# A two-layer attention trunk: six buffers of transposed probabilities instead of three, and heads weighed in groups of four

## The chip, the cores and the metric

The kernel runs on one core of one Trainium2 chip. The metric is the device time of one execution in microseconds (us). TensorE (PE in the profile) multiplies matrices, VectorE (DVE), ScalarE (ACT) and GpSimd (POOL) do the rest, SyncE (SP) issues most of the loads. Each engine works through its own list of instructions in order, and semaphores make one engine wait for another.

## The reference

Two layers (DEPTH = 2) over 256 tokens of 1024 numbers. Only the attention of a layer is touched by the change:

```python
h = rms_norm(x, norm_mix[l])
qkv = (h @ w_in[l]).reshape(B, S, 3, N_HEADS_MIX, HEAD_DIM)   # 16 heads of 64
...
s = jnp.einsum('bqhd,bkhd->bhqk', qs, k) * scale              # scores of a head
p = jax.nn.softmax(jnp.where(mask, s, -jnp.inf), axis=-1)     # 256 x 256, causal
o = jnp.einsum('bhqk,bkhd->bqhd', p, v)                       # "weighing" the values
...
x = x + mix.reshape(B, S, MIX_WIDTH) @ w_out[l]
x = x + memory_cross_attention(...)
x = x + swiglu(rms_norm(x, norm_ffn[l]), w_gate_up[l], w_down[l])
```

Heads 0 to 3 combine two softmaxes each; heads 4 to 15 have one.

## The kernel before

Every large product is computed from a high and a low part of both factors, in three passes (high by high, high by low, low by high). ScalarE makes the high part of each loaded weight (`whi`, L605), VectorE the low part (`wlo`, L923).

**The order of the attention.** Each layer's first part is written as one loop over steps `g` = 0 to 101, and every engine has its own copy of that loop. In each step TensorE first does the small attention pieces that the tables name for that step, and then one "filler": four matrix products of 512 columns each (L1557) or, from step 93, two (L1628). The fillers of steps 0 to 71 are the projection to q, k and v, 72 to 83 the keys and values of the memory, 84 to 92 the first half of the output projection, 93 to 101 parts of its second half. The tables say at which step a piece stands: `S_AT[d]` the scores of a pair of softmaxes (L1686), `T_AT[m]` the transposes of head m's probabilities (three transposes, L1698; called T7 for head 7 below), `V_AT` the weighing of the values.

**Weighing.** Heads 0 to 3 are weighed one at a time (L1712 to L1714). Heads 4 to 15 go two at a time, `weigh_v_duo(m)` for heads m and m + 1 (L1734; called duo 4, duo 6 and so on): both heads lie side by side in the array, each in 64 of its columns, which the profile shows as 128*64. The transposes and the fillers use all 128*128, the scores 64 rows (64*128). The trace has two instructions for each product of this kind, so a duo is eight of them.

**The chain of one head.** Scores on TensorE; mask and maximum on VectorE (`mask_max`, L1170); exponentials on ScalarE (`exps`, L697); division by the sum on VectorE (`divide(m)`, L1211 and L1213); transposes on TensorE into PSUM bank 2; a copy of that bank on ScalarE (`probT_out(m)`, L706; called copy 7 below); weighing on TensorE. There is one PSUM bank for the transposes, so the transposes of head m wait for the copy of head m - 1:

```python
pe.wait_ge(divided.sem, divided.at(layer, m - DIFF + 1))
if m:
    pe.wait_ge(pT_out.sem, pT_out.at(layer, m))
```

Copies go to three buffers in turn (`probT[m % 3]`), so copy m waits until head m - 3 has been weighed.

**Around it on ScalarE and VectorE.** ScalarE's list in a step: the copies of projection results (`chunk_out`, `mkv_tile` L735), then `probT_out`, then `exps`, then `heads_hi` (L724), and in every sixth step a `split_hi` of a weight (L605, about 1.9 us). VectorE's list: `mask_max`, `divide`, `heads_lo`, and one step after each `split_hi` the matching `split_lo` (L923, about 2.3 us). `build_heads(0)` (L1664) transposes the finished heads 0 to 3 in step 79 and waits for `norm_heads` on GpSimd (L515).

Of the kernel before, what the change touches and what calls it, by code (L numbers as in the profile page):

```python
# [29 lines left out]
P = 128  # L30
# [4 lines left out]
ACT = mybir.ActivationFunctionType  # L35
# [3 lines left out]
SEQ = 256  # L39
DEPTH = 2  # L40
HD = 64
HEADS = 16
# [58 lines left out]
def trunk(nc, x, mem, w, gains, consts, out):  # L101
    with ExitStack() as ctx:
        def sb(name, shape, dt=F32):
            return ctx.enter_context(nc.sbuf_tensor(name, shape, dt))

        def signal(name, per_layer=1):
            return Signal(ctx.enter_context(nc.semaphore(name)), per_layer)
# [7 lines left out]
        mem_sb = sb("mem_sb", [P, T, D])  # L115
# [11 lines left out]
        sq = sb("sq", [P, T * D])  # L127
        prob = [sq[:, 512 * b:512 * b + 512] for b in range(4)]
        probT_all = sb("probT", [P, 3 * 384])
        probT = [probT_all[:, 384 * b:384 * b + 384] for b in range(3)]  # L130
        sqc = sb("sqc", [P, T, 512])
        kvm = sb("kvm", [P, T, 2 * MEM_W])
        kmT = sb("kmT", [P, 2, SEQ])
# [65 lines left out]
        ps = ctx.enter_context(nc.psum_tensor("ps", [P, 8, 512], F32))  # L199
# [77 lines left out]
        pT_out = signal("pT_out", HEADS)  # L277
        pv = signal("pv", HEADS)
# [176 lines left out]
        def _(pool):  # L455
# [37 lines left out]
            def split_lo(layer, u, n=2048):  # L493

                s = u % RING
                pool.wait_ge(hi_done[s].sem, hi_done[s].at(layer, fill(u) + 1))
                pool.tensor_tensor(wlo[s][:, 0:n], raw[s][:, 0:n], whi[s][:, 0:n].bitcast(F32), ALU.subtract)\  # L497
                    .then_inc(lo_done[s].sem, 1)
# [20 lines left out]
            for layer in range(DEPTH):  # L519
# [38 lines left out]

                for u in range(DVE_LO, U_MQ):
                    split_lo(layer, u)  # L560
# [18 lines left out]
        def _(act):  # L579
# [58 lines left out]
            for layer in range(DEPTH):  # L638
# [62 lines left out]

                def probT_out(m):
                    act.wait_ge(pT_ps.sem, pT_ps.at(layer, m + 1))
                    if m >= 3:
                        act.wait_ge(pv.sem, pv.at(layer, m - 2))
                    act.activation(probT[m % 3], ps[:, 2, 0:384], ACT.Copy).then_inc(pT_out.sem, 1)  # L706

                def square_sub():

# [28 lines left out]
                for g in range(6, LAST + 1):  # L738
# [10 lines left out]
                    for m in range(HEADS):  # L749
                        if g == T_AT[m]:  # L750
                            probT_out(m)
# [155 lines left out]
        def _(dve):  # L907
# [134 lines left out]
            for layer in range(DEPTH):  # L1042
# [195 lines left out]
                for g in range(6, LAST + 1):  # L1238
# [9 lines left out]
                    for e in range(4):  # L1248
                        if g == QKT_AT[e]:
                            qkT_out(e)  # L1250
                        if g == 12 * QK_CHUNKS[e] + 13:
                            reduce_squares(e)
                    if g == V_AT[DIFF - 1] + 1:
                        diff_out()
# [14 lines left out]
                    for e in range(3):  # L1269
                        if g == HB_AT[e]:  # L1270
                            heads_lo(e)
                    if g % 6 == 1 and g // 6 + 2 < DVE_LO:
                        split_lo(layer, g // 6 + 2)
# [194 lines left out]
        def _(pe):  # L1468
# [50 lines left out]
            for layer in range(DEPTH):  # L1519
# [169 lines left out]
                def transpose_p(m):  # L1689
                    n = 2 * m if m < DIFF else m + DIFF  # L1690
                    if m < DIFF:
                        pe.wait_ge(combined.sem, combined.at(layer, m + 1))
                    else:
# [3 lines that stand above are left out]
                    for b in range(3):  # L1697
                        ins = pe.transpose(ps[:, 2, b * P:(b + 1) * P], prob[n % 4][:, b * P:(b + 1) * P], ident)  # L1698
                    ins.then_inc(pT_ps.sem, 1)

                def weigh_v(m):
                    pe.wait_ge(pT_out.sem, pT_out.at(layer, m + 1))
                    if m == 0:

                        pe.wait_ge(qkT_act.sem, qkT_act.at(layer, 3 if V_CHUNKS[0] == 4 else 2))
                        pe.wait_ge(qkT_dve.sem, qkT_dve.at(layer, 3 if V_CHUNKS[0] == 4 else 2))
                    if m == 0:
                        pe.wait_ge(proj_out.sem, proj_out.at(layer, T * (V_CHUNKS[0] + 1)))
                    p = probT[m % 3]
                    bank, a = pv_place(m)  # L1710
                    v = qkv[:, :, 2 * D + m * HD:2 * D + (m + 1) * HD]
                    pe.matmul(ps[:, bank, a:a + HD], p[:, 0:P], v[:, 0, :], start=True, stop=True)  # L1712
                    pe.matmul(ps[:, bank + 1, a:a + HD], p[:, P:2 * P], v[:, 0, :], start=True, stop=False)
                    pe.matmul(ps[:, bank + 1, a:a + HD], p[:, 2 * P:3 * P], v[:, 1, :], start=False, stop=True)\  # L1714
                      .then_inc(pv.sem, 1)

                def weigh_v_duo(m):


                    pe.wait_ge(pT_out.sem, pT_out.at(layer, m + 2))  # L1720
                    if m == DIFF:

                        pe.wait_ge(o_read.sem, o_read.at(layer, 1))
                    if m == 8:
                        pe.wait_ge(proj_out.sem, proj_out.at(layer, T * (V_CHUNKS[1] + 1)))
                    if m == 12:

                        pe.wait_ge(nmax.sem, nmax.at(layer, NS))
                    bank, a = H_BANKS[m // 4], SEQ * (m // 2 % 2)
                    for key, first in ((0, 0), (1, P)):  # L1730
                        for i in range(2):
                            v = qkv[:, key, 2 * D + (m + i) * HD:2 * D + (m + i + 1) * HD]
                            p = probT[(m + i) % 3][:, 2 * P * key:2 * P * key + SEQ - first]
                            ins = pe.matmul(ps[i * HD:(i + 1) * HD, bank, a + first:a + SEQ], v, p,  # L1734
                                            start=key == 0, stop=key == 1)
                            if key == 1:
                                ins.then_inc(pv.sem, 1)

                for g in range(LAST + 1):
                    for n in range(2, 4):  # L1740
                        if layer == 0 and g == FIRST_AT[n - 2]:
                            build_x(0, X_MIX, FIRST_ORDER[n])
                    if layer and g == 3:
                        for q in range(2, 4):
                            build_x(layer, X_MIX, q)
                    for q in range(4):
                        if layer == 0 and g == MEM_AT[q]:
                            build_mem(q)
                    for m in range(DIFF):
                        if g == V_AT[m]:  # L1750
                            weigh_v(m)
                    for m in range(DIFF, HEADS, 2):
                        if g == V_AT[m + 1]:
                            weigh_v_duo(m)
                    for m in range(0, HEADS, 2):
                        if g == T_AT[m]:
                            transpose_p(m)
                    for d in range(DUOS):
                        if g == S_AT[d]:
                            if d == 0:  # L1760
                                pe.wait_ge(qkT_act.sem, qkT_act.at(layer, 2))
                                pe.wait_ge(qkT_dve.sem, qkT_dve.at(layer, 2))
                            if d == HALF_DUO:
                                pe.wait_ge(qkT_act.sem, qkT_act.at(layer, 4))
                                pe.wait_ge(qkT_dve.sem, qkT_dve.at(layer, 4))
                            score(d)
                    for m in range(1, HEADS, 2):
                        if g == T_AT[m]:
                            transpose_p(m)
                    for e in range(4):  # L1770
                        if g == QKT_AT[e]:
                            transpose_qk(e)
                    for e in range(N_BUILD):
                        if g == HB_AT[e]:
                            build_heads(e)
                    if g < FILLERS:
                        filler(g)
                    elif g < FILLERS + 3 * len(OUT1_EARLY):
                        (c, t), part = OUT1_EARLY[(g - FILLERS) // 3], (g - FILLERS) % 3
                        out1_half(c, t, part, 0)  # L1780
# [233 lines left out]
QKT_AT = (32, 43, 58, 72)  # L2014
COMBINE_AFTER = (4, 2, 4, 4)
S_AT = (45, 47, 55, 61, 67, 70, 73, 78, 83, 86)
T_AT = (54, 57, 64, 69, 71, 72, 76, 77, 79, 80, 84, 85, 87, 90, 91, 92)
V_AT = (64, 69, 69, 71, 77, 77, 79, 79, 83, 83, 88, 88, 92, 92, 97, 97)
V_CHUNKS = (4, 5)
SUMS = [(0, 0, 0), (0, 0, 1), (1, 0, 0), (1, 0, 1), (1, 1, 0), (2, 0, 0), (2, 0, 1), (2, 1, 0)]  # L2020
SUB_AT = 76
# [7 lines left out]
MEM_ROOT_AT = 40  # L2029
LAST = max(FILLERS + 3 * len(OUT1_EARLY) - 1, V_AT[-1])  # L2030

# [14 lines left out]


DVE_LO = U_MQ


HALF_DUO = DIFF + (8 - DIFF) // 2
# [2 lines left out]
def pv_place(m):  # L2054

    return (3, (m % 8) * HD) if m < 12 else (0, (m - 12) * HD)
# [114 lines left out]
```

## Time and profile before

| | |
|---|---|
| median of 3 runs | 700.59 us (700.29 to 700.87) |
| the profiled execution's own time | 700.66 us |
| its span (first to last instruction) | 698.9 us |
| TensorE busy | 688.2 us, 98% of the span |
| VectorE busy | 505.4 us, 72% |
| ScalarE busy | 393.4 us, 56% |
| GpSimd busy | 90.5 us, 13% |
| TensorE's clock granted | 9 tenths or more in all 40 slices |

The execution's own time is 1.8 us longer than its span. The attention of the first layer lies at about 55 to 135 us, that of the second 341.7 us later. A matmul record runs from the start to a modelled end, and consecutive records overlap; so TensorE counts as busy also while the next matmul waits, and what a piece costs is read from the distance between starts.

### The profile page before, as it was taken

Reading aid. Unit: us, or ns where it says so; the run is one execution under the profiler, and the core shown is the slowest. Engines: PE = TensorE matmul, PEld = TensorE weight load, DVE = VectorE, ACT = ScalarE, POOL = GpSimd, SP = SyncE. Lnnn points to the kernel's source line nnn. Section 1 sums busy time; section 2 is a strip of 40 time slices with the busy share of each in tenths; the row PEclk is TensorE's granted clock in tenths of the full one; section 3 lists DMA queues with packets and bytes.
Section 4 is the critical chain, followed back from the end, with each engine's and each line's share of the span. In section 5 each row is a group of like instructions: output and inputs, shape, how many; then the busy total and the mean of one; then the engine's idle time right before and its main releaser. Section 6 shows DMA issues by size and latency. Waiting matters only on the chain.

```text
span 698.9 us, 10774 instructions
## 1 busy us (share of the span) xinstructions
PE 688.2 (98%) x3782; PEld 571.1 (82%) x3782; DVE 505.4 (72%) x1015; ACT 393.4 (56%) x645; POOL 90.5 (13%) x88
## 2 busy tenths in 40 slices
PE   9999999999999999999999999999999999999998
PEld 7876776787988888888888778678798888888886
DVE  5899977585766666666679898875677666666665
ACT  6965776477444444444566658764774444444442
POOL 6131110218000000000032210202530000000000
PEclk9999999999999999999999999999999999999999
DMA  9944341245576666566556635213374666666641
GB/s 324 331 131 171 123 172 51 80 121 156 157 216 193 181 180 180 180 180 183 186 173 202 225 115 181 62 60 120 88 215 133 199 199 198 197 197 194 187 120 61
DMA packets 121249, 115.66 MB, mean 165 GB/s; under 512 B 2688, under 2 KB 95104, under 8 KB 121216
## 3 DMA queue, kind: packets, MB, share of 16 engines
q1 hardware_dynamic: 120640, 114.31, 52.5%
q10 hardware_dynamic: 576, 0.93, 0.4%
q8 instruction: 19, 0.31, 0.2%
q14 instruction: 14, 0.11, 0.1%
HBM read 114.17 MB, written 1.05 MB: 165 GB/s over the span
## 4 chain that ended last, share of the span: by engine, by line
PE 83%; DVE 9%; ACT 4%; DMA 1%; issue 1%; SPq 0%; POOL 0%; DVEq 0%; ACTq 0%
PE ps L1931 21%; PE ps L1557 15%; PE ps L1936 11%; PE ps L1975 6%; PE ps L1976 6%; PE ps L1977 6%; DVE wlo L923 3%; PE ps L1628 3%; PE ps L1956 3%; PE ps L1686 2%; PE ps L1504 2%; PE ps L1870 2%; PE ps L1698 2%; PE ps L1734 1%; PE ps L1477 1%; DMA raw<-in_w_in 1%
## 5 line engine op out<-in xcount | busy, mean ns | idle before, releaser
L923 DVE TENSOR_TENSOR wlo<-raw,whi 128x2048 fp32r<-128x2048 f32 (+1 forms) x95 | 211.9, 2247 | 41.6 <-ACT whi L605 39.2
L605 ACT ACTIVATE whi<-raw 128x2048 fp32r<-128x2048 f32 (+1 forms) x102 | 188.7, 1876 | 14.7 <-PE ps L1557 8.1
L1931 PE MATMUL ps<-both,whi 128*128 128x512 f32 x640 | 159.2, 391 | 0.0
L1931 PEld LDWEIGHTS ps<-both,whi 128*128 128x128 f32 x640 | 117.6, 188 | 22.7
L1557 PE MATMUL ps<-whi,both 128*128 128x512 f32 x384 | 99.4, 396 | 0.2 <-ACT both L617 0.2
L1936 PEld LDWEIGHTS ps<-both,wlo 128*128 128x128 f32 x640 | 87.3, 190 | 6.2
L861 ACT ACTIVATE qkv<-ps 128x512 f32<-128x512 f32 x42 | 25.2, 599 | 115.9 <-PE ps L1936 114.0
L1936 PE MATMUL ps<-both,wlo 128*128 128x256 f32 x640 | 89.2, 282 | 0.0
L1557 PEld LDWEIGHTS ps<-whi,both 128*128 128x128 f32 x384 | 70.5, 188 | 16.0 <-issue 1.7
L1975 PE MATMUL ps<-whi,ahi 128*128 128x512 f32 x176 | 69.1, 393 | 0.0
L1976 PE MATMUL ps<-wlo,ahi 128*128 128x512 f32 x176 | 69.0, 392 | 0.0
L1977 PE MATMUL ps<-whi,alo 128*128 128x512 f32 x176 | 68.5, 389 | 0.0
L1399 DVE TENSOR_TENSOR qkv<-ps,qkv 128x512 f32<-128x512 f32 x42 | 28.9, 688 | 47.1 <-ACT qkv L861 47.0
L497 POOL TENSOR_TENSOR wlo<-raw,whi 128x2048 fp32r<-128x2048 f32 x7 | 32.0, 4595 | 184.7 <-DVE wlo L1453 179.6
L869 ACT ACTIVATE qkv<-qkv 128x256 f32<-128x256 f32 x44 | 18.4, 418 | 63.0 <-DVE qkv L1404 63.0
L1557 PE MATMUL ps<-wlo,both 128*128 128x512 f32 x192 | 53.5, 401 | 0.1
L697 ACT ACTIVATE sq<-sq,nm 128x128 f32<-128x128 f32 x80 | 35.5, 449 | 19.4 <-DVE nm L1170 19.4
L1557 PEld LDWEIGHTS ps<-wlo,both 128*128 128x128 f32 x192 | 34.5, 188 | 9.9 <-issue 2.7
L617 ACT ACTIVATE both<-ps,starter 128x128 fp32r<-128x128 f32 x96 | 26.6, 379 | 24.7 <-PE ps L1477 24.7
L1977 PEld LDWEIGHTS ps<-whi,alo 128*128 128x128 f32 x176 | 33.1, 188 | 7.2
L1975 PEld LDWEIGHTS ps<-whi,ahi 128*128 128x128 f32 x176 | 33.2, 189 | 5.8
L1976 PEld LDWEIGHTS ps<-wlo,ahi 128*128 128x128 f32 x176 | 33.2, 189 | 5.2
(212 smaller groups left out, 910.0 us busy)
## 6 DMA issues: line engine op xcount, KB each, us to landing
raw<-in_w_gate_up SPq DMA_DIRECT2D x88, 512.0 KB, 5.0
raw<-in_w_in SPq DMA_DIRECT2D x23, 1024.0 KB, 5.4
raw<-in_w_down SPq DMA_DIRECT2D x22, 1024.0 KB, 4.9
raw<-in_w_out SPq DMA_DIRECT2D x8, 1024.0 KB, 5.1
raw<-in_w_mkv SPq DMA_DIRECT2D x4, 1024.0 KB, 5.3
raw<-in_w_mq SPq DMA_DIRECT2D x4, 512.0 KB, 3.4
raw<-in_w_mo SPq DMA_DIRECT2D x2, 1024.0 KB, 4.8
xs<-in_x SPq DMA_DIRECT2D x4, 256.0 KB, 5.4
```

Source lines behind the costliest of these rows:

```text
L497: pool.tensor_tensor(wlo[s][:, 0:n], raw[s][:, 0:n], whi[s][:, 0:n].bitcast(F32), ALU.subtract)\
L605: ins = act.activation(whi[s][:, cols], raw[s][:, cols], ACT.Copy)
L617: ins = act.activation(thi[:, c, tok], ps[:, X_BANKS[b][q], k * P:(k + 1) * P], ACT.Copy, scale=gain)
L697: ins = act.activation(prob[n % 4][:, a:b], prob[n % 4][:, a:b], ACT.Exp, bias=nm[:, n, t:t + 1], scale=-1.0, accum_out=zs[:, n, t:t + 1])
L923: ins = dve.tensor_tensor(wlo[s][:, cols], raw[s][:, cols], hi, ALU.subtract)
L1399: dve.tensor_tensor(gu[b], gu_banks(b, 0), small_gu[b], ALU.add).then_inc(gu_done.sem, 1)
L1557: ins = pe.matmul(ps[:, acc, :], x_part[:, k0 + k, t * P:(t + 1) * P], w_part[s][:, 512 * k:512 * k + 512], start=first and k == 0 and par ...
L1931: pe.matmul(ps[:, bank, :], whi[s][:, a:a + P], both[:, :, k, :], start=(k == 0), stop=False)
L1936: ins = pe.matmul(ps[:, bank, 0:256], wlo[s][:, a:a + P], thi[:, k, :], start=False, stop=(k == KC - 1))
L1975: pe.matmul(acc, ahi[b][:, tok], whi[s][:, a:a + 512], start=first, stop=False)
L1976: pe.matmul(acc, ahi[b][:, tok], wlo[s][:, a:a + 512], start=False, stop=False)
L1977: ins = pe.matmul(acc, alo[b][:, tok], whi[s][:, a:a + 512], start=False, stop=last)
```

## The change

Three more buffers for the transposed probabilities are taken from the memory that holds the loaded `mem` input (which nothing reads after step 22 of the first layer); copy m now goes to buffer m % 6 and waits for the weighing of head m - 6. The order in a step changes so that all transposes stand behind the scores. Of the tables, T10 and T11 move one step earlier (84, 85 to 83, 84), duo 4 moves from step 77 to 79, next to duo 6; duo 10 from 88 to 86, next to the last scores; duo 12 from 92 to 97, next to duo 14.

```diff
-        probT = [probT_all[:, 384 * b:384 * b + 384] for b in range(3)]
+        late_mem = mem_sb[:].rearrange("p t d -> p (t d)")
+        probT = [(probT_all if b < 3 else late_mem)[:, 384 * (b % 3):384 * (b % 3) + 384] for b in range(PT_BUFFERS)]
...
-                    if m >= 3:
-                        act.wait_ge(pv.sem, pv.at(layer, m - 2))
-                    act.activation(probT[m % 3], ps[:, 2, 0:384], ACT.Copy).then_inc(pT_out.sem, 1)
+                    if m >= PT_BUFFERS:
+                        act.wait_ge(pv.sem, pv.at(layer, m - PT_BUFFERS + 1))
+                    act.activation(probT[m % PT_BUFFERS], ps[:, 2, 0:384], ACT.Copy).then_inc(pT_out.sem, 1)
...
-                    for m in range(0, HEADS, 2):
-                        if g == T_AT[m]:
-                            transpose_p(m)
                     for d in range(DUOS):
                         if g == S_AT[d]:
...
-                    for m in range(1, HEADS, 2):
+                    for m in range(HEADS):
                         if g == T_AT[m]:
                             transpose_p(m)
...
-T_AT = (54, 57, 64, 69, 71, 72, 76, 77, 79, 80, 84, 85, 87, 90, 91, 92)
-V_AT = (64, 69, 69, 71, 77, 77, 79, 79, 83, 83, 88, 88, 92, 92, 97, 97)
+T_AT = (54, 57, 64, 69, 71, 72, 76, 77, 79, 80, 83, 84, 87, 90, 91, 92)
+V_AT = (64, 69, 69, 71, 79, 79, 79, 79, 83, 83, 86, 86, 97, 97, 97, 97)
...
+PT_BUFFERS = 6
```

No instruction is added or taken away; VectorE's, GpSimd's and SyncE's lists stay as they are. Three places of the changed order matter below.

TensorE, steps 76 to 79 before: T6, a filler, duo 4 and T7, a filler, scores, a filler, duo 6, T8 and the heads' transposes (each L1734 pair of rows is one duo).

```order
L1698 MATMUL ps<-starter,sq 128x128 x3
L1557 MATMUL ps<-wlo,mhi 128x512 x4
L1734 MATMUL ps<-probT,qkv 64x256 x2
L1734 MATMUL ps<-probT,qkv 64x128 x2
L1698 MATMUL ps<-starter,sq 128x128 x3
L1557 MATMUL ps<-whi,mlo 128x512 x4
L1686 MATMUL ps<-kT,qT 128x128 x2
L1686 MATMUL ps<-kT,qT 128x256 x2
L1557 MATMUL ps<-whi,mhi 128x512 x4
L1734 MATMUL ps<-probT,qkv 64x256 x2
L1734 MATMUL ps<-probT,qkv 64x128 x2
L1698 MATMUL ps<-starter,sq 128x128 x3
```

The same stretch of the change (its line numbers are one higher; mem_sb names the buffers 3 to 5):

```order
L1699 MATMUL ps<-starter,sq 128x128 x3
L1558 MATMUL ps<-wlo,mhi 128x512 x4
L1699 MATMUL ps<-starter,sq 128x128 x3
L1558 MATMUL ps<-whi,mlo 128x512 x4
L1687 MATMUL ps<-kT,qT 128x128 x2
L1687 MATMUL ps<-kT,qT 128x256 x2
L1558 MATMUL ps<-whi,mhi 128x512 x4
L1735 MATMUL ps<-mem_sb,qkv 64x256 x2
L1735 MATMUL ps<-mem_sb,qkv 64x128 x2
L1735 MATMUL ps<-probT,qkv 64x256 x2
L1735 MATMUL ps<-probT,qkv 64x128 x2
L1699 MATMUL ps<-starter,sq 128x128 x3
```

Duo 4 has left its place ahead of T7, which now follows the filler of step 76 directly, and stands ahead of duo 6.

ScalarE, steps 81 to 85 before: the copy of the memory's first tile and `heads_hi(1)`, the memory's second tile, copy 10, the exponentials of head 12, a `split_hi`, copy 11, and the exponentials of head 13.

```order
L735 ACTIVATE kvm<-ps,mem_r 128x512
L724 ACTIVATE hhi<-ps 128x512
L735 ACTIVATE kvm<-ps,mem_r 128x512
L706 ACTIVATE probT<-ps 128x384
L697 ACTIVATE sq,zs<-sq,nm 128x128
L697 ACTIVATE sq,zs<-sq,nm 128x256
L605 ACTIVATE whi<-raw 128x2048
L706 ACTIVATE probT<-ps 128x384
L697 ACTIVATE sq,zs<-sq,nm 128x128
```

The same in the change:

```order
L736 ACTIVATE kvm<-ps,mem_r 128x512
L725 ACTIVATE hhi<-ps 128x512
L707 ACTIVATE mem_sb<-ps 128x384
L736 ACTIVATE kvm<-ps,mem_r 128x512
L707 ACTIVATE mem_sb<-ps 128x384
L698 ACTIVATE sq,zs<-sq,nm 128x128
L698 ACTIVATE sq,zs<-sq,nm 128x256
L606 ACTIVATE whi<-raw 128x2048
L698 ACTIVATE sq,zs<-sq,nm 128x128
```

Copy 10 now stands ahead of the memory's second tile, and copy 11 ahead of the exponentials of head 12 and of the `split_hi`.

TensorE, steps 90 to 93 before: T13, T14, then duo 12 and T15, each followed by its filler.

```order
L1698 MATMUL ps<-starter,sq 128x128 x3
L1557 MATMUL ps<-whi,hhi 128x512 x4
L1698 MATMUL ps<-starter,sq 128x128 x3
L1557 MATMUL ps<-wlo,hhi 128x512 x4
L1734 MATMUL ps<-probT,qkv 64x256 x2
L1734 MATMUL ps<-probT,qkv 64x128 x2
L1698 MATMUL ps<-starter,sq 128x128 x3
L1557 MATMUL ps<-whi,hlo 128x512 x4
L1628 MATMUL ps<-whi,hhi 128x512 x2
```

The same in the change:

```order
L1699 MATMUL ps<-starter,sq 128x128 x3
L1558 MATMUL ps<-whi,hhi 128x512 x4
L1699 MATMUL ps<-starter,sq 128x128 x3
L1558 MATMUL ps<-wlo,hhi 128x512 x4
L1699 MATMUL ps<-starter,sq 128x128 x3
L1558 MATMUL ps<-whi,hlo 128x512 x4
L1629 MATMUL ps<-whi,hhi 128x512 x2
```

Duo 12 no longer stands between the filler of step 91 and T15; it comes four fillers further on, ahead of duo 14.

## Rows read from the trace of the kernel before

**Rows 1.** The page: busy time, and the chain that ended last.

```profile
PE 688.2 (98%) x3782; PEld 571.1 (82%) x3782; DVE 505.4 (72%) x1015; ACT 393.4 (56%) x645; POOL 90.5 (13%) x88
...
PE 83%; DVE 9%; ACT 4%; DMA 1%; issue 1%; SPq 0%; POOL 0%; DVEq 0%; ACTq 0%
```

**Rows 2.** Windows over steps 75 to 97, both layers: busy us (instructions), granted clock.

```profile
96.00:131.00 35.00, 35.00 (x207) 24.85 (x207) 27.22 (x78) 23.99 (x58) 4.90 (x4) 1.00 0.20 64
438.00:473.00 35.00, 35.00 (x208) 24.77 (x204) 27.24 (x78) 23.70 (x56) 5.20 (x4) 1.00 0.22 65
```

**Rows 3.** Timeline of TensorE, steps 76 to 79: start us, length us, what.

```profile
99.65 0.49 PE L1698 MATMUL ps<-starter,sq 128*128 128x128 f32 x3
...
101.00 0.87 PE L1734 MATMUL ps<-probT,qkv 128*64 128x256 f32 x8
101.80 0.55 PE L1698 MATMUL ps<-starter,sq 128*128 128x128 f32 x3
...
105.18 0.87 PE L1734 MATMUL ps<-probT,qkv 128*64 128x256 f32 x8
105.98 0.55 PE L1698 MATMUL ps<-starter,sq 128*128 128x128 f32 x3
106.52 0.66 PE L1664 MATMUL ps<-starter,qkv 128*128 128x128 f32 x4
```

**Rows 4.** Timeline of VectorE ahead of T7: a weight's low part, then divide(7).

```profile
98.50 2.29 DVE L923 TENSOR_TENSOR wlo<-raw,whi 128x2048 fp32r<-128x2048 f32 x1
...
100.91 0.55 DVE L1213 TENSOR_SCALAR sq<-sq,rz 128x128 f32<-128x128 f32 x2
```

**Rows 5.** Narrow windows on duo 4: from its third and from its fourth pair.

```profile
101.48 0.39 PE L1734 MATMUL ps<-probT,qkv 128*64 128x128 f32 x4
...
101.59 0.28 PE L1734 MATMUL ps<-probT,qkv 128*64 128x128 f32 x2
```

**Rows 6.** Timeline of GpSimd: the end of norm_heads.

```profile
105.19 1.28 POOL L515 TENSOR_TENSOR qkv<-qkv,small 128x512 f32<-128x512 f32 x1
```

**Rows 7.** Timeline of TensorE, steps 84 to 97, and T15 of the second layer.

```profile
113.82 0.49 PE L1698 MATMUL ps<-starter,sq 128*128 128x128 f32 x3
...
115.23 0.52 PE L1698 MATMUL ps<-starter,sq 128*128 128x128 f32 x3
...
122.59 0.49 PE L1698 MATMUL ps<-starter,sq 128*128 128x128 f32 x3
...
123.85 0.49 PE L1698 MATMUL ps<-starter,sq 128*128 128x128 f32 x3
...
125.20 0.87 PE L1734 MATMUL ps<-probT,qkv 128*64 128x256 f32 x8
126.00 0.55 PE L1698 MATMUL ps<-starter,sq 128*128 128x128 f32 x3
126.31 1.17 PE L1557 MATMUL ps<-whi,hlo 128*128 128x512 f32 x4
...
130.03 0.74 PE L1628 MATMUL ps<-wlo,hhi 128*128 128x512 f32 x2
...
467.69 0.55 PE L1698 MATMUL ps<-starter,sq 128*128 128x128 f32 x3
```

**Rows 8.** Timeline of ScalarE: memory tile, copies 10, 13, 14; in brackets idle time and releaser.

```profile
114.02 0.69 ACT L735 ACTIVATE kvm<-ps,mem_r 128x512 f32<-128x512 f32 x1 [3.12 <-PE ps L1557]
114.60 0.48 ACT L706 ACTIVATE probT<-ps 128x384 f32<-128x384 f32 x1
...
123.12 0.49 ACT L706 ACTIVATE probT<-ps 128x384 f32<-128x384 f32 x1 [0.46 <-PE ps L1698]
...
125.31 0.48 ACT L706 ACTIVATE probT<-ps 128x384 f32<-128x384 f32 x1
```

**Rows 9.** Timeline of VectorE: the low part behind the split_hi; divide(13).

```profile
117.79 2.29 DVE L923 TENSOR_TENSOR wlo<-raw,whi 128x2048 fp32r<-128x2048 f32 x1 [1.05 <-ACT whi L605]
...
121.54 0.55 DVE L1213 TENSOR_SCALAR sq<-sq,rz 128x128 f32<-128x128 f32 x2
```

More of the change, by code:

```diff
@@ L1708, in weigh_v @@
                         pe.wait_ge(proj_out.sem, proj_out.at(layer, T * (V_CHUNKS[0] + 1)))
-                    p = probT[m % 3]
+                    p = probT[m % PT_BUFFERS]
                     bank, a = pv_place(m)
@@ L1732, in weigh_v_duo @@
                             v = qkv[:, key, 2 * D + (m + i) * HD:2 * D + (m + i + 1) * HD]
-                            p = probT[(m + i) % 3][:, 2 * P * key:2 * P * key + SEQ - first]
+                            p = probT[(m + i) % PT_BUFFERS][:, 2 * P * key:2 * P * key + SEQ - first]
                             ins = pe.matmul(ps[i * HD:(i + 1) * HD, bank, a + first:a + SEQ], v, p,
```

## The prediction

> **What bounds the kernel now.** Read the page first. TensorE is busy for 98% of the span and makes 83% of the chain that ended last [rows 1]. For the stretch that the change touches I then asked for windows: TensorE is busy for 35.00 of 35.00 us at a granted clock of 1.00 (2.4 GHz), in both layers [rows 2]. A reader might conclude that only the length of TensorE's list counts there. That is not so: a record of a matmul reaches past the start of the next, so a wait of a few tenths hides in it. The timeline shows such waits when starts are compared. From T13 to T14 pass 1.26 us with one filler between; from T10 to T11, the same two pieces, 1.41 [rows 7]. The .15 more is a wait for copy 10, which ends at 114.60 + .48 = 115.08, .15 ahead of T11 [rows 8]. So the place to read is the timeline of TensorE beside those of VectorE and ScalarE, from step 76 on: which of the three is last at each transpose.
>
> The rows here are the first layer's. The second repeats them 341.69 us later (T15 at 467.69 for 126.00 [rows 7]), so each sum is taken twice. It is made against the profiled execution's 700.66 us, .07 above the median of the runs.
>
> **What is removed.** A duo costs more than its products because the array is divided differently for it. From its start to that of the transposes behind it pass .80 us (101.00 to 101.80, 105.18 to 105.98) [rows 3]. Its third pair takes .11 and its fourth, of the same size, .21, since the transposes begin behind it [rows 5]. A second duo directly behind the first saves that tenth, and perhaps the start-up in the first two pairs: these take .48, where four times the .11 of a half-sized pair make .44. I take .66 for the second duo of a group; its bounds are .66 and the .80 of a separate one.
>
> The Trainium skill, TensorEngine Tiling (Array Packing), Key Properties, says that a change of tiling mode, unlike a change of tile, drains TensorE; the .21 beside .11 agrees. By that rule alone the change takes drains away and adds nothing, and the time would be that of the first rival below.
>
> **First group, duo 4 to duo 6 (steps 76 to 80).** With duo 4 gone T7 would start 1.26 after T6, at 100.91 instead of 101.80. But T7 needs divide(7), and VectorE, which has a weight's low part from 98.50 on, ends that division only at 100.91 + .55 = 101.46 [rows 3, 4]. So T7 starts at about 101.5. TensorE takes its matmuls in order, so all fillers behind T7 wait too. Of .89 only .3 arrives; .6 turns into a new wait. The rest of the stretch up to the weighing moves as a block by .3: the group starts at 104.88, takes .80 + .66, and T8 starts at 106.34, .36 later than before. The heads' transposes behind it started at 106.52, .54 after T8, held by GpSimd until 105.19 + 1.28 = 106.47 [rows 3, 6]; three transposes without a wait take about .39 (from T15 to its filler pass .31 [rows 7], which starts right behind the third, and a fourth would come about .08 later). They now start at 106.73 and wait for nothing. TensorE leaves step 79 some .15 to .2 late. I take .15, since the first transpose after a wait is itself slower by some hundredths.
>
> **T10, T11 and the scores (steps 83 to 89).** T10 behind the scores and ahead of step 83's filler costs about .3 there (the .31 after T15 [rows 7]). With the .15, that filler ends about .4 later, and so does the copy of the memory's second tile on ScalarE, which stood idle for it (114.02, 3.12 idle [rows 8]). Copy 10 no longer stands behind that tile, so T11's .15 wait goes; but now copy 11 stands there in its place. All behind moves by .4: the exponentials of head 12, the `split_hi`, the low part on VectorE (which waited 1.05 for it, 117.79), `mask_max` and divide(13), then ending at 121.54 + .55 + .4 = 122.49 [rows 9]. Duo 10 beside the last scores loses a change of shape on one side, which I put at .15 (a duo's extra tenth behind, a few hundredths ahead). So TensorE reaches T13 early, and is held by divide(13) until about 122.55; before, T13 started at 122.59 [rows 7]. What was won since step 83 is lost here.
>
> **Second group, duo 12 to duo 14 (steps 90 to 97).** Copy 13 follows T13 and starts at 123.1 as before; then ScalarE makes one `split_hi`, and copy 14 starts 2.19 after copy 13, at 125.3, and ends at 125.8 [rows 8]. T15 needs it, and with the latency seen at T11 starts at about 125.9. Before it was 126.00, and the .80 of duo 12 (from 125.20) lay inside that wait [rows 7]: a piece at no cost. Now T14 at 123.85 is followed by its filler and T15 is ready at 125.11, so TensorE stands for .8. From T15 on it is .1 early, and still has duo 12 to do, which costs .66 in the group. The filler behind the group started at 130.03 and now starts at 130.03 - .1 + .66 = 130.6 [rows 7].
>
> **Sum.** +.5 to +.55 us per layer, about +1.0 for both: 700.66 + 1.0, less .07 for the median, gives 701.6 us. More buffers alone cost nothing: the copies are the same in number and size, and none was held by the three buffers at a place above. Behind the second group TensorE is followed by all others (copy and addition of the output projection wait for it), so I let the .5 pass through whole.
>
> **Bounds.** If the .4 on ScalarE and VectorE did not arrive (copy 11 finding room in idle time), T13 would go about .3 and T15 about .3 earlier, and a layer would lose .25. If the second duo of each group costs .80, the first group hands on .3 instead of .15, the chain to T15 moves by .15, and a layer loses .5 + .15 + .14 = .8. So 701.1 to 702.2.
>
> **The rivals.**
>
> *The drains saved arrive whole (faster).* Per layer: duo 4 now costs .89 + .05 (T7 to its filler is slower behind a duo) and would cost .66, so .28 saved; duo 12 the same; duo 10 .15; T11's wait .15; the wait for GpSimd .15. That is 1.0, twice 2.0: 698.6 us. For it speaks rows 5. Against it: it needs divide(7) by 100.85 and copy 14 by 125.0, and both end .6 to .8 later [rows 4, 8]. It decides if VectorE or ScalarE turn out not to be what the transposes wait for. Chance .09.
>
> *The group costs as much as two duos and hands its lateness on (clearly slower).* Sharing of array columns gives nothing if the new buffers, read in turn with the old, slow the pairs or if the drain lies in each duo. Price .8 a layer as above, and .1 more where the later T10 delays the memory's tile further: 1.8, 702.4 us. It decides from a second duo of .75 on, since the loss then passes 1.4. For it: no row shows two duos together. Against: equal pairs inside a duo follow at .11. Chance .15.
>
> *The loss is absorbed behind the attention (no change).* If something that TensorE does not feed held the output projection or the memory attention, half a microsecond would vanish there: 700.7 us. Against it: TensorE makes most of the chain [rows 1], and where ScalarE stands idle here it is TensorE that ends it [rows 8]. Chance .14.
>
> *The forecast*, waits in place of drains, 701.6: .62.
>
> **Chances and range.** 0.2% is 1.4 us, about what a measurement of this kernel can tell from no change. Faster than 699.2 is the first rival: .09. Slower than 702.0 is the second: .15. The rest, .76, is no change by that measure, though I expect it on the slower side. The range takes in the forecast with its bounds, the absorbed case, and the dear group: 700.3 to 702.4; outside are the first rival and the tails, less than 2 in 10.
>
> **What the profile of the changed kernel would show.** T7 at about 101.5, ended by VectorE's divide(7), not at 100.9. The two groups as one row of sixteen instructions, 1.45 to 1.5 long between starts. The heads' transposes near 106.7 without waiting. T11 near 114.2 without its wait. T13 held by VectorE near 122.55. T15 near 125.9, held by ScalarE's copy, with .8 of standing ahead of it. The first L1629 behind the second group at 130.5 to 130.6. The prediction is wrong if T7 or T15 starts early, if the group is longer than 1.55, or if the half microsecond at 130 us is gone by the start of the feed-forward part.

## The result, and the profile after

The changed kernel takes 701.53 us (median of 21 runs, 701.12 to 702.14) beside 700.36 us for the kernel before in the same runs: a ratio of 1.0017, 95% interval 1.0011 to 1.0023. It is 1.17 us slower, inside the forecast range and next to the forecast 701.6. The profiled execution took 701.5 us, its span 699.7 us.

The page of the changed kernel, its busy times and the chain that ended last, which answer to [rows 1]:

```profile
PE 686.0 (98%) x3782; PEld 570.6 (82%) x3782; DVE 506.2 (72%) x1015; ACT 393.3 (56%) x645; POOL 90.4 (13%) x88
...
PE 78%; DVE 11%; ACT 7%; issue 2%; DMA 1%; SPq 1%; POOL 0%; ACTq 0%; DVEq 0%
```

TensorE is busy for 2.2 us less and the time is longer; its share of the chain fell from 83% to 78%, and that of VectorE and ScalarE rose. Waiting has come in. The windows on the stretch that the change touches show where (length, then busy us and instructions of PE, PEld, DVE, ACT, POOL, then the granted clock; the answer to [rows 2], the first window moved by the .31 us explained below, the second laid 342.25 behind it):

```profile
95.68:130.68 35.00, 33.76 (x205) 24.44 (x205) 27.34 (x77) 23.61 (x58) 4.84 (x4) 1.00 0.19 64
437.93:472.93 35.00, 33.76 (x205) 24.44 (x205) 27.35 (x77) 23.61 (x58) 4.83 (x4) 1.00 0.19 62
```

TensorE is no longer busy throughout: 33.76 of 35.00 in both layers, at the same clock of 1.00. The timeline says what it waits for. A caution first: everything up to T6 lies .31 us earlier in this execution than in the one before (T6 at 99.33, before 99.65). That is scatter between executions: in the twelve kept here T6 lies anywhere from 99.24 to 99.72, though TensorE's list is the same up to it. So distances are compared from T6, or .31 is added.

TensorE from step 76 on (start us, length us; in brackets idle time and what ended it):

```profile
99.33 0.49 PE L1699 MATMUL ps<-starter,sq 128*128 128x128 f32 x3
...
101.19 0.55 PE L1699 MATMUL ps<-starter,sq 128*128 128x128 f32 x3 [0.44 <-DVE sq L1214]
...
104.56 0.87 PE L1735 MATMUL ps<-mem_sb,qkv 128*64 128x256 f32 x8
105.27 0.82 PE L1735 MATMUL ps<-probT,qkv 128*64 128x256 f32 x8
106.02 0.55 PE L1699 MATMUL ps<-starter,sq 128*128 128x128 f32 x3
106.40 0.60 PE L1665 MATMUL ps<-starter,qkv 128*128 128x128 f32 x4
...
113.92 0.49 PE L1699 MATMUL ps<-starter,sq 128*128 128x128 f32 x3
...
122.25 0.55 PE L1699 MATMUL ps<-starter,sq 128*128 128x128 f32 x3
...
123.57 0.49 PE L1699 MATMUL ps<-starter,sq 128*128 128x128 f32 x3
...
125.66 0.52 PE L1699 MATMUL ps<-starter,sq 128*128 128x128 f32 x3 [0.66 <-ACT probT L707]
...
128.85 1.08 PE L1735 MATMUL ps<-probT,qkv 128*64 128x256 f32 x9
...
130.30 0.73 PE L1629 MATMUL ps<-wlo,hhi 128*128 128x512 f32 x2
...
441.60 0.27 PE L1699 MATMUL ps<-starter,sq 128*128 128x128 f32 x1
```

The reader sees two brackets that were not there: T7 at 101.19 waits for VectorE, T15 at 125.66 for ScalarE. Between them stand the two groups: 104.56 to 106.02 is 1.46, 128.85 to 130.30 is 1.45. The second duo of the first group starts .71 after the first and T8 .75 behind that, so the second costs 1.46 - .80 = .66. The last row is the first transpose of T6 in the second layer: 342.27 after T6 of the first, where it was 341.70 before (99.65 [rows 3] to the row below). That distance is the cost of one whole layer, and free of the scatter at the start; the change adds .57 to it. It serves as the measure of every experiment below, read from rows rounded to .01.

```profile
441.35 0.49 PE L1698 MATMUL ps<-starter,sq 128*128 128x128 f32 x3
```

VectorE, the producers of T7 and T13 (answers to [rows 4, 9]):

```profile
98.18 2.29 DVE L924 TENSOR_TENSOR wlo<-raw,whi 128x2048 fp32r<-128x2048 f32 x1
...
100.59 0.55 DVE L1214 TENSOR_SCALAR sq<-sq,rz 128x128 f32<-128x128 f32 x2
...
117.88 2.29 DVE L924 TENSOR_TENSOR wlo<-raw,whi 128x2048 fp32r<-128x2048 f32 x1 [1.05 <-ACT whi L606]
...
121.64 0.55 DVE L1214 TENSOR_SCALAR sq<-sq,rz 128x128 f32<-128x128 f32 x2
```

ScalarE, copy 10, the memory's second tile, copy 11, copies 13 and 14 with the `split_hi` between them (answers to [rows 8]):

```profile
113.18 0.49 ACT L707 ACTIVATE mem_sb<-ps 128x384 f32<-128x384 f32 x1 [2.42 <-PE ps L1699]
114.12 0.69 ACT L736 ACTIVATE kvm<-ps,mem_r 128x512 f32<-128x512 f32 x1 [0.45 <-PE ps L1558]
114.70 0.48 ACT L707 ACTIVATE mem_sb<-ps 128x384 f32<-128x384 f32 x1
...
122.84 0.49 ACT L707 ACTIVATE probT<-ps 128x384 f32<-128x384 f32 x1
123.23 1.91 ACT L606 ACTIVATE whi<-raw 128x2048 fp32r<-128x2048 f32 x1
125.03 0.48 ACT L707 ACTIVATE probT<-ps 128x384 f32<-128x384 f32 x1
```

Each pair closes: divide(7) ends at 100.59 + .55 = 101.14 and T7 starts at 101.19; divide(13) ends at 122.19 and T13 starts at 122.25; copy 14 ends at 125.51 and T15 starts at 125.66. T13 has no bracket although TensorE reached it early; its start lies behind divide(13) by the same .05 to .06 as that of T7.

### The profile page after: what moved, and what is told of

It reads as the page before. It is cut to its first block, busy times and chain, and to the rows that moved or that the text cites. A ratio compares the mean times of both kernels' runs of the same rounds, so it can differ in the third digit from the quotient of the medians.

```text
span 699.7 us, 10768 instructions
## 1 busy us (share of the span) xinstructions
PE 686.0 (98%) x3782; PEld 570.6 (82%) x3782; DVE 506.2 (72%) x1015; ACT 393.3 (56%) x645; POOL 90.4 (13%) x88
## 4 chain that ended last, share of the span: by engine, by line
PE 78%; DVE 11%; ACT 7%; issue 2%; DMA 1%; SPq 1%; POOL 0%; ACTq 0%; DVEq 0%
PE ps L1929 21%; PE ps L1558 11%; PE ps L1934 11%; PE ps L1973 6%; PE ps L1974 6%; PE ps L1975 6%; DVE wlo L924 4%; PE ps L1954 3%; PE ps L1629 3%; ACT whi L606 2%; PE ps L1505 2%; PE ps L1868 2%; DVE sq L1171 1%; PE ps L1478 1%; ACT sq L698 1%
```

## The experiments

**The theories.** *Waits in place of drains* (the forecast): the removed changes of array shape are a real saving, but T7 and T15 wait for divide(7) and copy 14, so the duos that covered these waits now cost their own length in the group. *Dear group* (rival): what costs is the group itself or the later buffers. *Drains arrive whole* (rival) has fallen with the result. The first four runs take the change apart; the others move what the transposes wait for. "Layer" below is the distance from T6 to T6 less the 341.70 of before; a run's median (of 11 runs, 8 in experiment 8) stands beside that of the kernel before on the same chip, and the ratio with its 95% interval behind it. The edits of 2 and 3 are shown against experiment 1, that of 8 against 7, those of 9 and 10 against 8, the others against the changed kernel. Line numbers are up to 14 higher in the four runs that split the weight (7 to 10).

**1. The buffers alone**, with the tables of before:

```diff
-T_AT = (..., 80, 83, 84, 87, 90, 91, 92)
-V_AT = (64, 69, 69, 71, 79, 79, 79, 79, 83, 83, 86, 86, 97, 97, 97, 97)
+T_AT = (..., 80, 84, 85, 87, 90, 91, 92)
+V_AT = (64, 69, 69, 71, 77, 77, 79, 79, 83, 83, 88, 88, 92, 92, 97, 97)
```

> The six buffers and the new order of transposes and scores inside a step, with the tables of before. Theory of the waits (each saved change of shape turns into a wait of TensorE for VectorE or ScalarE): no copy was held by the three buffers, so 0.0 us against the kernel before, within 0.3. Rival (the buffers in the memory of the mem input are slower to write or to read, or the group is dear because of them): the whole +1.2 us or a good part of it.

Measured: 700.33 beside 700.41, ratio 0.9999 (0.9990 to 1.0008); layer -.01. The buffers cost nothing. The new order within a step is not tried by this run: with the tables of before, no step has both scores and transposes. It matters only at T10, in experiment 4.

**2. The first group alone** (old T_AT, six buffers, duo 4 next to duo 6):

```diff
-V_AT = (64, 69, 69, 71, 77, 77, 79, 79, 83, 83, 88, 88, 92, 92, 97, 97)
+V_AT = (64, 69, 69, 71, 79, 79, 79, 79, 83, 83, 88, 88, 92, 92, 97, 97)
```

> Six buffers, and of the tables only duo 4 moved to step 79 beside duo 6. Waits: T7 waits for divide(7) until about 0.3 us before its old start, T8 comes 0.35 later, the heads' transposes no longer wait for GpSimd, and TensorE leaves step 79 0.13 to 0.15 late; with the rest as before this lateness is handed on whole, 0.13 a layer, +0.3 us in all. Drains arrive whole: 0.28 saved a layer, -0.6 us. Group as dear as two duos: +0.6 us.

Measured: 700.63 beside 700.41, 1.0002 (0.9993 to 1.0011); layer +.12. From T6, T7 comes .29 earlier and T8 .35 later, as in the whole change.

**3. The second group alone** (old T_AT, six buffers, duo 12 next to duo 14):

```diff
-V_AT = (64, 69, 69, 71, 77, 77, 79, 79, 83, 83, 88, 88, 92, 92, 97, 97)
+V_AT = (64, 69, 69, 71, 77, 77, 79, 79, 83, 83, 88, 88, 97, 97, 97, 97)
```

> Six buffers, and of the tables only duo 12 moved to step 97 beside duo 14. Waits: T15 still starts near 125.9 in the first layer, held by copy 14, with 0.8 us of standing ahead of it; the first output product behind the group comes 0.5 to 0.55 later than before; +1.1 us in all, nearly the whole loss of the change. Drains arrive whole: -0.6 us. Group as dear as two duos: +1.4 us.

Measured: 701.32 beside 700.41, 1.0013 (1.0004 to 1.0022); layer +.50. T15 comes only .09 earlier although .80 of work ahead of it is gone, and waits .66 beyond the modelled end of the filler. Most of the loss is here. T15, and T6 of the second layer (the first layer's stands at 99.67):

```profile
125.93 0.52 PE L1699 MATMUL ps<-starter,sq 128*128 128x128 f32 x3 [0.66 <-ACT probT L707]
...
441.87 0.49 PE L1699 MATMUL ps<-starter,sq 128*128 128x128 f32 x3
```

**4. T10, T11 and duo 10 alone** (new T_AT, no groups):

```diff
-V_AT = (64, 69, 69, 71, 79, 79, 79, 79, 83, 83, 86, 86, 97, 97, 97, 97)
+V_AT = (64, 69, 69, 71, 77, 77, 79, 79, 83, 83, 86, 86, 92, 92, 97, 97)
```

> Six buffers, T10 and T11 a step earlier, duo 10 beside the last scores; duo 4 and duo 12 stay where they were. Waits: T11 does not wait any more; the chain memory tile, copy 11, exponentials, split, divide(13) comes 0.25 to 0.3 later and holds T13 at about 122.4 instead of 122.59; from there 0.15 to 0.2 a layer is kept up to the end, -0.3 us in all. Drains arrive whole: 0.15 for duo 10 and 0.15 for T11 and some hundredths for T10, -0.7 us. Behind it the group plays no part.

Measured: 700.34 beside 700.41, 0.9998 (0.9989 to 1.0007); layer -.14. TensorE and VectorE at T13 and T14:

```profile
122.33 0.55 PE L1699 MATMUL ps<-starter,sq 128*128 128x128 f32 x3
...
123.65 0.49 PE L1699 MATMUL ps<-starter,sq 128*128 128x128 f32 x3
```

```profile
121.72 0.55 DVE L1214 TENSOR_SCALAR sq<-sq,rz 128x128 f32<-128x128 f32 x2
...
122.98 0.55 DVE L1214 TENSOR_SCALAR sq<-sq,rz 128x128 f32<-128x128 f32 x2
```

divide(13) ends at 122.27 and holds T13 until 122.33. T13 is .18 early; from it to T14 pass 1.32 where the same two pieces took 1.26 [rows 7]. The .06 lies in T13 itself: its filler follows after .30 (122.63), before after .25 (122.59 to 122.84), so transposes behind a wait are slower. T14 waits for nothing: divide(14) ends at 123.53, and from the last matmul ahead to T14 pass .24, as before. T14 is only .12 early, where .15 to .2 were expected. The parts nearly add up: +.12 + .50 - .14 = +.48 a layer for +.57 measured, and +.22 + .91 - .07 = +1.06 us for +1.17.

**5. The change with duo 12 put back:**

```diff
-V_AT = (64, 69, 69, 71, 79, 79, 79, 79, 83, 83, 86, 86, 97, 97, 97, 97)
+V_AT = (64, 69, 69, 71, 79, 79, 79, 79, 83, 83, 86, 86, 92, 92, 97, 97)
```

> The changed kernel with duo 12 alone put back to step 92, ahead of T15. Waits: T15 starts at the same time as in the change, near 125.95, and duo 12 lies in its wait at no cost; the last group is one duo shorter by 0.65: -0.6 a layer, -1.2 us against the change, level with the kernel before within 0.2 us. Drains arrive whole: a change of shape more, +0.3 a layer, +0.6 us against the change.

Measured: 700.63 beside 700.42, 1.0002 (0.9993 to 1.0011); layer +.06. Undoing this one move takes .96 us of the 1.17 away (1.2 was expected), and .51 a layer (.6 expected).

**6. The change with divide(7) one step earlier**, ahead of the low part of a weight on VectorE (N_AT names the steps of the divisions, from head 4 on):

```diff
-N_AT = (69, 70, 72, 74, 76, 78, 81, 82, 85, 86, 89, 90)
+N_AT = (69, 70, 72, 73, 76, 78, 81, 82, 85, 86, 89, 90)
```

> The changed kernel with divide(7) alone one step earlier, ahead of the weight's low part on VectorE. Waits: T7 starts 0.9 before its old time instead of 0.3, T8 0.3 before it, but then the heads' transposes wait for GpSimd until 106.5 in the time scale of the first layer before, so that TensorE leaves step 79 at its old time: of the 0.6 won ahead of T7 only the 0.15 of lateness goes, and T15, 0.15 earlier than in the change, hands it on: -0.15 a layer, -0.3 us against the change, +0.8 to +0.9 against the kernel before. Theory that the wait ahead of T7 was the whole loss of the first group: -0.6 a layer, -1.2 us against the change.

Measured: 701.27 beside 700.36, 1.0011 (1.0002 to 1.0021); layer +.42. From T6, T7 comes .89 earlier than before, so the wait for divide(7) was all that held it. But T8 comes only .30 earlier and T9 not at all. TensorE at T8 and the heads' transposes, and GpSimd ahead of them:

```profile
105.50 0.55 PE L1699 MATMUL ps<-starter,sq 128*128 128x128 f32 x3
106.33 0.66 PE L1665 MATMUL ps<-starter,qkv 128*128 128x128 f32 x4 [0.28 <-POOL qkv L516]
```

```profile
104.86 1.42 POOL L516 TENSOR_TENSOR qkv<-qkv,small 128x512 f32<-128x512 f32 x1
```

The heads' transposes start .83 behind T8, held by `norm_heads`, which ends at 106.28. The gain went into the wait that stood there before.

**7. The change with the last `split_hi` of the attention in two halves**, the second behind copy 14:

```diff
+            def split_last(layer, half):
...
+                cols = slice(1024 * half, 1024 * half + 1024)
+                ins = act.activation(whi[s][:, cols], raw[s][:, cols], ACT.Copy)
...
-                    if g % 6 == 0 and g // 6 + 2 < U_MQ:
+                    if g % 6 == 0 and g // 6 + 2 < U_MQ - 1:
...
+                    if g in (90, 91):
+                        split_last(layer, g - 90)
```

> The changed kernel, with ScalarE's last split_hi of step 90 in two halves: one behind copy 13 as before, one behind copy 14 and heads_hi(2). Theory of the waits: copy 14 then ends near 124.9 in the time scale of the first layer before, T15 starts when TensorE reaches it, near 125.1 instead of 125.9, and the 0.8 us of standing go: -0.8 a layer, -1.6 us against the change, 0.4 to 0.5 us below the kernel before. Rival (the loss lies in the group itself, not in the wait ahead of T15): as the change, +1.2 us against the kernel before.

Measured: 699.76 beside 700.42, 0.9991 (0.9982 to 1.0000); layer -.26. ScalarE between copy 13 and copy 14, and TensorE at T14, T15 and behind the second group:

```profile
123.19 0.49 ACT L719 ACTIVATE probT<-ps 128x384 f32<-128x384 f32 x1
123.58 1.05 ACT L619 ACTIVATE whi<-raw 128x1024 fp32r<-128x1024 f32 x1
124.53 0.48 ACT L719 ACTIVATE probT<-ps 128x384 f32<-128x384 f32 x1
```

```profile
123.92 0.49 PE L1713 MATMUL ps<-starter,sq 128*128 128x128 f32 x3
...
125.19 0.49 PE L1713 MATMUL ps<-starter,sq 128*128 128x128 f32 x3
...
128.36 1.08 PE L1749 MATMUL ps<-probT,qkv 128*64 128x256 f32 x9
...
129.81 0.73 PE L1643 MATMUL ps<-wlo,hhi 128*128 128x512 f32 x2
```

Copy 14 now starts 1.34 behind copy 13, where it was 2.19, and T15 follows T14 after 1.27 without a wait. The second group still takes 1.45. So it was copy 14, and what held copy 14 was the `split_hi` ahead of it; with that gone the change turns from a loss of .57 a layer into a gain of .26 (its ratio's interval just reaches 1), and the dear group has fallen.

**8. Both, and the heads' transposes one step later** (`HB_AT` names their step):

```diff
-HB_AT = (79, 81, 91)
+HB_AT = (80, 81, 91)
...
-N_AT = (69, 70, 72, 74, 76, 78, 81, 82, 85, 86, 89, 90)
+N_AT = (69, 70, 72, 73, 76, 78, 81, 82, 85, 86, 89, 90)
```

> The changed kernel with all three late pieces made earlier: the halves, divide(7) one step earlier and so ahead of a weight's low part on VectorE, and the heads' transposes one step later, so that they do not wait for GpSimd. Waits: T7 starts 0.9 before its old time, TensorE leaves step 80 about 0.4 early, T13 is held less (0.55 early), T15 1.4 early, and the first output product behind the group 0.8 early; twice, -1.6 us against the kernel before (ratio 0.9977). Then the saved changes of shape arrive, as the first rival of the prediction had it. Rival (the saving never was there): no better than the kernel before.

Measured: 698.58 beside 700.42 (8 runs), 0.9972 (0.9962 to 0.9983); layer -.96. It is the fastest of all. TensorE at T6, T7, T8, the filler and the heads' transposes, T15, the second group, and T6 of the second layer:

```profile
99.72 0.49 PE L1713 MATMUL ps<-starter,sq 128*128 128x128 f32 x3
...
100.98 0.49 PE L1713 MATMUL ps<-starter,sq 128*128 128x128 f32 x3
...
105.75 0.55 PE L1713 MATMUL ps<-starter,sq 128*128 128x128 f32 x3
106.06 1.18 PE L1572 MATMUL ps<-wlo,mhi 128*128 128x512 f32 x4
...
107.40 0.60 PE L1679 MATMUL ps<-starter,qkv 128*128 128x128 f32 x4
...
124.57 0.51 PE L1713 MATMUL ps<-starter,sq 128*128 128x128 f32 x3
...
129.21 0.73 PE L1643 MATMUL ps<-wlo,hhi 128*128 128x512 f32 x2
...
440.46 0.49 PE L1713 MATMUL ps<-starter,sq 128*128 128x128 f32 x3
```

T7 follows T6 after 1.26, with no wait, and the filler follows T8 at once. The product behind the second group starts 29.49 behind T6, before 30.38 (99.65 to 130.03). One wait is left: T13 starts at 122.01, .06 behind the end of divide(13) at 121.95, and stands about .3 for it: .53 after the last matmul ahead of it, where .23 pass before the change. No run here moved that division.

**9. The same with the heads' transposes back in step 79:**

```diff
-HB_AT = (80, 81, 91)
+HB_AT = (79, 81, 91)
```

> The run with all three pieces earlier, with the heads' transposes put back to step 79. Waits: they wait for GpSimd there, 0.4 on TensorE; T9 at its old time, T10 to T13 and T15 about 0.35 to 0.4 later than in the run with all three, +0.4 a layer, +0.8 us against it, about -1.0 against the kernel before. Rival (GpSimd's wait is hidden by the later waits): as the run with all three.

Measured: 699.62 beside 700.36, 0.9989 (0.9980 to 0.9998); layer -.41. This is .55 a layer less of a gain, where .4 was expected, and T9 stands where it stood before. The heads' transposes wait for GpSimd again:

```profile
106.17 0.66 PE L1679 MATMUL ps<-starter,qkv 128*128 128x128 f32 x4 [0.29 <-POOL qkv L516]
```

They start .83 behind T8 (105.34), where .39 pass without a wait. That makes .44 of the .55; the rest is not explained.

**10. The three moves without the groups** (T_AT and V_AT of before, with experiment 8's edits):

```diff
-V_AT = (64, 69, 69, 71, 79, 79, 79, 79, 83, 83, 86, 86, 97, 97, 97, 97)
+V_AT = (64, 69, 69, 71, 77, 77, 79, 79, 83, 83, 88, 88, 92, 92, 97, 97)
```

> The same three earlier pieces as in the run with all three, but with the tables of before: no groups, T10, T11 and duo 10 where they were. Waits: before, nothing but the heads' transposes (0.15, for GpSimd) and T11 (0.15) waited, and only the first of these goes, 0.15 a layer, -0.3 us. Its distance to the run with all three, 1.3 us, is then what the grouping is worth when nobody is late. Rival (the three pieces alone make the gain and the groups give nothing): as the run with all three.

Measured: 700.19 beside 700.42, 0.9999 (0.9990 to 1.0008); layer -.21. The moves by themselves are worth little; with the groups they give 1.6 us more (700.19 to 698.58). What experiment 8 has beyond this run is the groups, T10 and T11 a step earlier, and duo 10 in its new place; so its gain is that of the change's tables, set free. T6 of the second layer (the first layer's stands at 99.64):

```profile
441.13 0.49 PE L1713 MATMUL ps<-starter,sq 128*128 128x128 f32 x3
```

## Why the prediction was right

**First group: right.** T7 was foretold at 101.5, T8 at 106.34 and the heads' transposes at 106.73; with the .31 added they came at 101.50, 106.33 and 106.71. Experiment 6 shows that divide(7) was the whole of T7's wait, experiment 2 that the group alone makes a layer .12 longer, where .15 was summed.

**Second duo of a group at .66: right**, by both groups (1.46 and 1.45). The dear group would have needed .75.

**Steps 83 to 89: right.** The memory's tile came .41 later (114.12 + .31 beside 114.02), the low part on VectorE .40, divide(13) .41, and T11 lost its wait (114.23, foretold 114.2). T13 was foretold at 122.55 and came at 122.56. By itself this part brings T13 .18 forward and a layer .14 (experiment 4), so it is a gain; behind the first group, which hands on .12 to .14, T13 stands within .03 of where it stood. My expectation of experiment 4 was the mis-sized one: it left out the .06 by which T13 is slower behind its wait, though the prediction had named such hundredths.

**Second group: right in place, a little small.** T15 came at 125.97 for 125.9, and the product behind the group at 130.61 for 130.5 to 130.6. The term that was mis-sized is T15's lead: put at .1, it was .03. The prediction's own rows give 125.31 + .48 + .15 = 125.94, not 125.9, and copies 13 and 14 came .03 later than before (125.03 + .31 for 125.31). This makes .57 of .50 to .55 a layer, and 1.17 of 1.0 in all. That 701.53 lies so near 701.6 is in part luck: the loss was put .17 too low, and the kernel before .23 too high (700.59 then, 700.36 in these runs). And 1.4 us was too coarse for the least that a measurement can tell: 21 runs told 1.17 from nothing.

**Nothing was absorbed: right.** The first layer's .57 stands in full at T6 of the second; the span has grown by .8 with .31 gained at its start, 1.1 in all.

**The rival that the drains arrive whole** was right about the saving and wrong about its arriving. Between experiments 10 and 8 lie four of its terms: duo 4, duo 12, duo 10, and T11's wait (in experiment 10 T11 still comes 1.41 after T10). Their sum, .28 + .28 + .15 + .15 = .86 a layer, stands beside .96 - .21 = .75. Counted from T6, experiment 8 is ahead of 10 by .29 at T9 (duo 4), by .16 more at T13 (duo 10 and T11), and by .24 more at the product behind the second group (duo 12); the last .06 come later. The middle one falls short because T13 still stands for divide(13). The fifth term, .15 for GpSimd's wait, was .20: so much earlier does T10 come in experiment 10, where T7 and T8 stand where they stood before. The rival named its condition too, divide(7) by 100.85 and copy 14 by 125.0. With both met, and the heads' transposes moved out of GpSimd's way, the gain is 1.84 us, where the rival had 2.0. The Trainium skill, TensorEngine Tiling (Array Packing), Key Properties, has the rule that a change of tiling mode drains TensorE; the .29 and .24 agree with it in sign.

**Not settled:** the .09 a layer by which the whole change exceeds the sum of its three parts. At the product behind the second group it is not there yet: from T6 to it pass 30.36 in experiment 1, .15, .54 and -.09 more in experiments 2 to 4, which makes .60, and .61 more in the change. It arises behind the attention, in a part of the layer whose instructions the change leaves as they are. Each is one execution's distance, and the intervals of the parts' ratios are wider than the difference.

## What to carry to other kernels

A piece that stands ahead of a waiting instruction may cost nothing where it is and its full length where it is moved: before taking it away, look up on the other engines when the next semaphore will come, and move its producer first. The same tables made this kernel 1.2 us slower or 1.8 us faster, depending on three moves on VectorE, ScalarE and TensorE that by themselves were worth .2. Where several producers hold an engine in turn, freeing one only shows the next (experiments 6 and 9), so a single trial can look worth little.

## What the runs showed of the hardware

**Idle time understates a wait.** T15 starts 2.09 after T14, where 1.27 pass without a wait (experiment 7): .82 of standing, shown as .66. T7 starts 1.86 after T6 for a free 1.26: .60, shown as .44. At T13 of the changed kernel about .3 shows as nothing: T13 (122.25) starts .52 after the last matmul ahead of it, the row below, where .23 passed in the kernel before (122.36 to 122.59). The rest of each wait lies under the modelled end of the matmul ahead.

```profile
121.73 0.39 PE L1558 MATMUL ps<-whi,hlo 128*128 128x512 f32 x1
```

**VectorE and GpSimd hold each other up.** The division of head 9 on VectorE took 1.36 us in the changed kernel (1.07 before) where other divisions take .55. VectorE (first row), and GpSimd's last step of `norm_heads` at the same time:

```profile
105.12 1.36 DVE L1214 TENSOR_SCALAR sq<-sq,rz 128x128 f32<-128x128 f32 x2
```

```profile
104.87 1.27 POOL L516 TENSOR_TENSOR qkv<-qkv,small 128x512 f32<-128x512 f32 x1
```

GpSimd began first, and the division ended at 106.48, .34 behind GpSimd's 106.14. In experiment 6 the division began first, and it took its usual .55 while GpSimd's step took 1.42:

```profile
104.60 0.55 DVE L1214 TENSOR_SCALAR sq<-sq,rz 128x128 f32<-128x128 f32 x2
```

In experiment 8 the division was through at 105.41, and the low part of a weight behind it took 3.37 instead of 2.28, with GpSimd at work from 105.11 to 106.54:

```profile
104.86 0.55 DVE L1228 TENSOR_SCALAR sq<-sq,rz 128x128 f32<-128x128 f32 x2
105.33 3.37 DVE L938 TENSOR_TENSOR wlo<-raw,whi 128x2048 fp32r<-128x2048 f32 x1
```

The Trainium skill, SBUF — State Buffer, section SBUF: two separate sides, says that GpSimd shares a pair of ports with a VectorE instruction that has two inputs in SBUF or runs in a two-port mode, and that whoever starts first keeps the pair for its whole instruction. The low part has two such inputs; whether the division runs in such a mode no run shows. The three cases agree with the rule in who waits; no run here took GpSimd's step away to test the cause.
